# Two weight tiles side by side in the first stage of a layer kernel

**Profiler page.** One profiled execution on the slowest core, in us unless ns is written; L12 is line 12 of the kernel. 1 busy time (PEld: TensorE's weight loads), 2 busy tenths in 40 slices (PEclk: granted clock), 3 DMA queues, 4 the chain that ended last, 5 costly groups with the idle time before them and its releaser, 6 DMA issues. The chain is left out here.

```text
span 698.3 us, 18889 instructions; the slowest of 8 cores (684.9 to 698.3 us)
## 1 busy us (share of the span) xinstructions
PE 621.5 (89%) x8155; PEld 590.0 (84%) x8155; DVE 389.9 (56%) x795; ACT 252.8 (36%) x520; POOL 96.9 (14%) x176
## 2 busy tenths in 40 slices
PE   3689999999899998779888899787789999999994
PEld 3589999999899997778788899665579999999993
DVE  4775488788888723557566686274312355550033
ACT  5742154442543300324333334155514433231132
POOL 0000034345244510001221100200000011100000
PEclk9999999999999999899999999999889999999997
DMA  7621123444223327953432300120023998889831
GB/s 217 173 92 63 59 54 105 131 110 118 75 82 132 136 91 173 219 193 94 124 109 75 99 12 4 43 40 0 1 53 107 316 344 281 281 273 276 277 134 33
DMA packets 49555, 90.78 MB, mean 130 GB/s; under 512 B 8512, under 2 KB 30400, under 8 KB 49472
## 3 DMA queue, kind: packets, MB, share of 16 engines
q1 hardware_dynamic: 45504, 75.91, 37.2%
q0 software_dynamic: 3968, 13.66, 5.4%
HBM read 78.63 MB, written 10.92 MB: 128 GB/s over the span
## 5 line engine op out<-in xcount | busy, mean ns | idle before, releaser
L272 PE MATMUL fr_proj<-fr_Hh,fr_wh 128*128 128x344 f32 (+2 forms) x416 | 133.8, 322 | 1.8 <-DVE fr_cur L451 1.8
L272 PE MATMUL fr_proj<-fr_Hl,fr_wh 128*128 128x344 f32 (+2 forms) x416 | 131.5, 316 | 0.0
L272 PE MATMUL fr_proj<-fr_Hh,fr_wl 128*128 128x344 f32 (+2 forms) x416 | 131.4, 316 | 0.0
L1575 PE MATMUL tl_acc<-tl_xg,weights 128*128 128x136 f32 x704 | 82.5, 280 | 1.0 <-DMA weights<-dram_w_up 0.9
L1575 PEld LDWEIGHTS tl_acc<-tl_xg,weights 128*128 128x128 f32 x704 | 82.0, 190 | 1.4 <-ACT tl_ples L1626 1.0
L272 PEld LDWEIGHTS fr_proj<-fr_Hh,fr_wh 128*128 128x128 f32 x416 | 78.5, 189 | 4.8 <-issue 4.6
L272 PEld LDWEIGHTS fr_proj<-fr_Hl,fr_wh 128*128 128x128 f32 x416 | 78.4, 189 | 0.2
L272 PEld LDWEIGHTS fr_proj<-fr_Hh,fr_wl 128*128 128x128 f32 x416 | 78.4, 188 | 0.0
L1022 ACT ACTIVATE rc_z<-rc_lz 128x256 f32<-128x256 f32 x64 | 24.6, 384 | 74.1 <-DVE rc_um L961 68.4
L337 ACT ACTIVATE fr_wh<-fr_raw 128x1024 fp32r<-128x1024 f32 x21 | 22.2, 1058 | 66.0 <-PE fr_proj L272 59.6
L1575 PE MATMUL tl_acc<-tl_G,weights 128*128 128x134 f32 x352 | 41.6, 277 | 0.0
(11 more groups left out here) (316 smaller groups left out, 1231.1 us busy)
## 6 DMA issues: line engine op xcount, KB each, us to landing
weights<-dram_w_up SPq DMA_DIRECT2D x44, 512.0 KB, 5.8
fr_raw<-dram_w_in SPq DMA_DIRECT2D x26, 512.0 KB, 4.3
rc_chunk<-dram_rw SPq DMA_DIRECT2D x7, 1024.0 KB, 10.7
weights<-dram_w_down SPq DMA_DIRECT2D x16, 448.0 KB, 4.8
fr_X<-dram_xT SPq DMA_DIRECT2D x8, 515.0 KB, 5.6
weights<-dram_w_o SPq DMA_DIRECT2D x8, 512.0 KB, 9.8
weights<-dram_w_down SPq DMA_DIRECT2D x8, 512.0 KB, 4.7
weights<-dram_w_gate SPq DMA_DIRECT2D x8, 512.0 KB, 5.5
```

What stands on the lines that cost most here:

```text
L272: last = nc.tensor.matmul(proj[:, n % 4, 0:size], w[:, b, k], x[:, k, at:at + size], start=(k == 0 and q == 0), stop=(k == KD - 1 and q == 2))
L1575: last = nc.tensor.matmul(out, ring[:, n % W_RING, k], x, start=(k0 + k == 0), stop=(k0 + k == KTOTAL[kind] - 1))
```

**Timings so far.**

| what | value |
|---|---|
| median of 3 runs | 701.19 us |
| the profiled execution's own time | 700.42 us |
| its span on the slowest core (core 3) | 698.3 us |
| spans of the 8 cores | 684.9 to 698.3 us |
| TensorE (PE) busy | 621.5 us, 89% of the span |
| weight loads (PEld) busy | 590.0 us, 84% |
| VectorE (DVE) busy | 389.9 us, 56% |
| ScalarE (ACT) busy | 252.8 us, 36% |
| GpSimd (POOL) busy | 96.9 us, 14% |

**Task.**

```python
def _layer(x, pe, lp, lam_init, attend, shift0, wkv0, conv0):
    h = _rmsnorm(x, lp['g_mix_pre'])
    proj = h @ lp['w_in']                       # 1024 -> 3328
    q, k, v, pr = jnp.split(proj, IN_SPLITS, axis=-1)
    ...
    o_att = attend(q, k4, v, lam)
    o_rwkv, shift_new, wkv_new = _rwkv_group(pr, shift0, wkv0, lp)
    mix = jnp.concatenate([o_att.astype(x.dtype), o_rwkv], axis=-1) @ lp['w_o']
    x = x + _rmsnorm(mix, lp['g_mix_post'])
    f, conv_new = _conv_ffn(_rmsnorm(x, lp['g_ffn_pre']), conv0, lp)
    x = x + _rmsnorm(f, lp['g_ffn_post'])
    ...

def _rwkv_group(pr, prev, wkv0, lp):
    shifted = jnp.concatenate([prev[:, None, :].astype(pr.dtype), pr[:, :-1]], axis=1)
    m = pr + (shifted - pr) * lp['mu_shift']
    r, k, v, xw, xa, xg = jnp.split(m, SHIFT_SPLITS, axis=-1)
    w_log = -jax.nn.softplus(-(lp['w0'] + jnp.tanh(xw) @ lp['w2']).astype(f32)) - 0.5
    a = jax.nn.sigmoid((lp['a0'] + xa @ lp['a2']).astype(f32))
    g = (jax.nn.sigmoid(xg) @ lp['g2']).astype(f32)
    ...
```

**Change tried.** Tiles 24 and 16 stand at the head of the list and are multiplied together: in step k tile 24 takes slab k and tile 16 takes slab k - 1, in six banks (four of `proj`, two of `prep`). The mean is made behind them, in the two banks left, piece by piece, with a signal for each. Tile 25 takes a bank of the mean; the tiles from 20 on go round the four banks of `proj`. The second tile's weights are now fetched behind the first slab instead of the second, and rounded and split by ScalarE and VectorE between the first and the second slab.

```diff
--- before.py
+++ after.py
@@ -116,10 +116,11 @@
 Q_COLS = (LOC, L)
 
 
-TILES = (24, 25, 16, 20, 12, 17, 21, 13, 4, 5, 18, 22, 14, 6, 19, 23, 15, 7, 8, 0, 9, 1, 10, 2, 11, 3)
+TILES = (24, 16, 25, 20, 12, 17, 21, 13, 4, 5, 18, 22, 14, 6, 19, 23, 15, 7, 8, 0, 9, 1, 10, 2, 11, 3)
 SHIFTED = [t for t, tile in enumerate(TILES) if tile >= 12]
 
 SPLIT = [t for t, tile in enumerate(TILES) if 4 <= tile < 25]
+FIRST_FREE = 2 * len(FULL) + 1
 PIECES = ((0, 576), (576, TP - 576))
 REAL = (576, T - 576)
 NQ = 2 * NPAIR
@@ -190,6 +191,11 @@
         prep = kit.ps(ctx, "fr_prep", [P, 4, 512])
         pz, pq = prep[:, 0:2], prep[:, 2:4]
 
+
+        home = lambda n: proj[:, n] if n < 4 else prep[:, (0, 1, 3)[n - 4]] if n < FIRST_FREE else proj[:, (n - FIRST_FREE) % 4]
+
+        left = lambda n: n - FIRST_FREE + 1 if n < FIRST_FREE + 4 else n - 3
+
         sums, gates = (z[:, :, 0:2 * L].rearrange("p n (i t) -> p n i t", i=2) for z in (pz, pq))
         block = ctx.enter_context(nc.Block())
         two = lambda z: z.rearrange("p (n t) -> p n t", n=2)
@@ -223,7 +229,7 @@
                     sp.wait_ge(S["low"], k - 2)
                     sp.wait_ge(S["squared"], k - 2)
                 sp.dma_start(X[:, k % 3], x_view[:, k]).then_inc(loaded[k % 3], 16)
-                if k == 1:
+                if k == 0:
                     fetch(1)
             for dst, src in ((w2[0:64, :], "w2"), (w2[64:128, :], "a2"), (g2[:], "g2"), (blk[:], "blockones"), (reset[:], "reset")):
                 sp.dma_start(dst, a[src]).then_inc(S["const_in"], 16)
@@ -243,35 +249,45 @@
                     pe.wait_ge(S["local"], KD)
                     n = first_piece[t]
                     _, at, size = pieces[n]
-                    pe.wait_ge(S["evicted"], n - 3) if n >= 4 else None
+                    if n == FIRST_FREE - 1:
+                        pe.wait_ge(S["rooted"], 2)
+                    else:
+                        pe.wait_ge(S["evicted"], left(n))
                     for k in range(KD):
-                        last = nc.tensor.matmul(proj[:, n % 4, 0:size], raw[:, t % RAW, k], H[:, k, at - G_COLS[0]:at - G_COLS[0] + size],
+                        last = nc.tensor.matmul(home(n)[:, 0:size], raw[:, t % RAW, k], H[:, k, at - G_COLS[0]:at - G_COLS[0] + size],
                                                 start=(k == 0), stop=(k == KD - 1))
                     last.then_inc(S["multiplied"], 1)
                     return
                 b = sth[t] % 2
                 pe.wait_ge(S["residued"], sth[t] + 1)
-                if t == 0:
-
+                for n in range(first_piece[t], first_piece[t + 1]):
+                    _, at, size = pieces[n]
+                    pe.wait_ge(S["evicted"], left(n))
                     for k in range(KD):
-                        pe.wait_ge(S["low"], k + 1)
-                        for n in range(first_piece[1]):
+                        for q, (w, x) in enumerate(((wh, Hh), (wh, Hl), (wl, Hh))):
+                            last = nc.tensor.matmul(home(n)[:, 0:size], w[:, b, k], x[:, k, at:at + size],
+                                                    start=(k == 0 and q == 0), stop=(k == KD - 1 and q == 2))
+                    last.then_inc(S["multiplied"], 1)
+
+            def first_tiles():
+
+
+                for step in range(KD + 1):
+                    for t in range(2):
+                        k = step - t
+                        if k < 0 or k >= KD:
+                            continue
+                        if k == 0:
+                            pe.wait_ge(S["residued"], t + 1)
+                        if t == 0:
+                            pe.wait_ge(S["low"], k + 1)
+                        for n in range(first_piece[t], first_piece[t + 1]):
                             _, at, size = pieces[n]
                             for q, (w, x) in enumerate(((wh, Hh), (wh, Hl), (wl, Hh))):
-                                last = nc.tensor.matmul(proj[:, n, 0:size], w[:, 0, k], x[:, k, at:at + size],
+                                last = nc.tensor.matmul(home(n)[:, 0:size], w[:, t, k], x[:, k, at:at + size],
                                                         start=(k == 0 and q == 0), stop=(k == KD - 1 and q == 2))
                             if k == KD - 1:
                                 last.then_inc(S["multiplied"], 1)
-                    return
-                for n in range(first_piece[t], first_piece[t + 1]):
-                    _, at, size = pieces[n]
-                    if n >= 4:
-                        pe.wait_ge(S["evicted"], n - 3)
-                    for k in range(KD):
-                        for q, (w, x) in enumerate(((wh, Hh), (wh, Hl), (wl, Hh))):
-                            last = nc.tensor.matmul(proj[:, n % 4, 0:size], w[:, b, k], x[:, k, at:at + size],
-                                                    start=(k == 0 and q == 0), stop=(k == KD - 1 and q == 2))
-                    last.then_inc(S["multiplied"], 1)
 
             def split_product(dst, lhsT, rhs, width, sem):
                 for n in range(2):
@@ -283,6 +299,7 @@
                 p, h = q // 2, q % 2
                 cs = slice(p * P, (p + 1) * P)
                 if q == 0:
+                    pe.wait_ge(S["evicted"], FIRST_FREE)
                     pe.wait_ge(S["const_in"], 80)
                     pe.wait_ge(S["xw"], 1)
                     pe.wait_ge(S["xg2"], 1)
@@ -309,15 +326,16 @@
                     last = nc.tensor.matmul(gates[:, p // 2, p % 2], g2[:, p * P:(p + 1) * P], XG[:], start=True, stop=True)
                 last.then_inc(S["g"], 1)
 
-            for t in range(MT_IN):
+            first_tiles()
+            pe.wait_ge(S["summed"], KD)
+            pe.wait_ge(S["made"], 2)
+            for n, (at, size) in enumerate(FULL):
+                if n == 2:
+                    pe.wait_ge(S["rooted"], 1)
+                last = nc.tensor.matmul(prep[:, 2 + n % 2, 0:size], big[:, 0:P], acc[:, at:at + size], start=True, stop=True)
+                last.then_inc(S["mean"], 1)
+            for t in range(2, MT_IN):
                 products(t)
-                if t == 0:
-
-                    pe.wait_ge(S["summed"], KD)
-                    pe.wait_ge(S["made"], 2)
-                    for n, (at, size) in enumerate(FULL):
-                        last = nc.tensor.matmul(prep[:, n, 0:size], big[:, 0:P], acc[:, at:at + size], start=True, stop=True)
-                    last.then_inc(S["mean"], 1)
                 for q in range(NQ):
                     if Z_SLOT[q] == t:
                         first_products(q)
@@ -400,11 +418,11 @@
                 if k >= 2:
                     act.wait_ge(S["summed"], k - 1)
                 nc.scalar.activation(sq[:, k % 2], X[:, k % 3], ACT.Square).then_inc(S["squared"], 1)
-            round_up(1)
-            round_up(2)
-            act.wait_ge(S["mean"], 1)
+                if k == 0:
+                    round_up(1)
             for n, (at, size) in enumerate(FULL):
-                nc.scalar.activation(R[:, at:at + size], prep[:, n, 0:size], ACT.Sqrt, bias=epsc[:, 0:1]).then_inc(S["rooted"], 1)
+                act.wait_ge(S["mean"], n + 1)
+                nc.scalar.activation(R[:, at:at + size], prep[:, 2 + n % 2, 0:size], ACT.Sqrt, bias=epsc[:, 0:1]).then_inc(S["rooted"], 1)
             for t in range(MT_IN):
                 if t >= 2:
                     round_up(t + 1)
@@ -414,7 +432,7 @@
                     act.wait_ge(S["mixed"], 1)
                     nc.scalar.activation(X12[0:64, :], X12[0:64, :], ACT.Tanh).then_inc(S["xw"], 1)
                 if t == 3:
-                    act.wait_ge(S["mixed"], 2)
+                    act.wait_ge(S["mixed"], 3)
                     nc.scalar.activation(XG[:], XG[:], ACT.Tanh, scale=0.5).then_inc(S["xg1"], 1)
                 for q in range(NQ):
                     if Z_SLOT[q] + 1 == t:
@@ -448,7 +466,7 @@
                         dve.wait_ge(S["mixed"], nth[t] - 1)
                 else:
                     dst = kT[:, tile - 4, here] if 4 <= tile < 8 else vT[:, tile - 8, here] if tile >= 8 else qT[:, tile]
-                tt(dst, proj[:, n % 4, 0:size], R[:, here], ALU.mult).then_inc(S["evicted"], 1)
+                tt(dst, home(n)[:, 0:size], R[:, here], ALU.mult).then_inc(S["evicted"], 1)
 
             def mix(t):
 
@@ -569,14 +587,14 @@
                 else:
                     dve.wait_ge(S["summed"], k)
                     tt(acc[:], acc[:], sq[:, k % 2], ALU.add).then_inc(S["summed"], 1)
+                if k == 0:
+                    residue(1)
             ts(omu[:], mu, -1.0, 1.0, ALU.mult, ALU.add).then_inc(S["made"], 1)
             ts(hc[:, 0:4], param("w0", 4), 0.5, None, ALU.mult).then_inc(S["made"], 1)
             ts(hc[:, 4:8], param("a0", 4), 0.5, None, ALU.mult).then_inc(S["made"], 1)
             ts(hc[:, 8:12], param("k_a", 4), -1.0, 1.0, ALU.mult, ALU.add).then_inc(S["made"], 1)
```

(4 more changed lines are left out.)

**Predicted.** It took TensorE, hardly stopping from about 39 us, as the bound, so tile 20's start moves the end. Tile 20 0.6 us later plus up to 1.3 us of slow restart made 1 to 2 us later: 702.5 us, within 698.0 to 706.5.

**Effect.** New time over old: 1.0059, so slower.

Slower: 704.25 us (median of 14 runs) against 699.76 us (median of 14) of the kernel before, measured beside it; the ratio is 1.0059, its 95% interval 1.0035 to 1.0083, so 2.4 to 5.8 us more. The profiled execution took 703.53 us; its slowest core (core 7) has a span of 701.4 us.

The account below looks back on a forecast made before the run.

Parts of the forecast that it names:

- the pace of the slab stage: Slab stage: TensorE, with 144 products taking 22.5 us from 11.7 us, ends near 36.5 us instead of 31.8.
- the first reciprocal: Behind the slab stage: starts near 38.2 us instead of 36.0.
- the three reciprocals and evictions: Chain behind the mean: takes the same 8.4 us as before (36.0 to 44.4).
- 4.4 us more to tile 20's residue: From tile 24's last eviction to the next residue's end: about 4.4 us with tile 16's evictions, 4.2 before.
- tile 20 would start 0.6 us later than before: Start of the third full tile: near 51.0 us, from 38.2 + 8.4 + 4.4, against 50.4 before.
- the wait of about 10 us: Ahead of tile 20: TensorE idles about 10 us, with only tile 25, about 2 us, left behind the mean.
- the 11.4 us saved in tile 16: Tile 16's 72 products, 0.157 us each: their saving is spent in the longer slab stage and the new wait.
- the slow restart: TensorE at tile 20, after about 10 us idle: may cost another 1.3 us.
- the mean's products: Between slab stage and first reciprocal: all of the mean taken as 3.5 us.
- The step itself: Mean comes one bank at a time, so the first reciprocal no longer waits for all 3.5 us of it.
- The likeliest case: Whole kernel: time within 0.5% of before, chance 0.66; 702.5 us likeliest.
- a chance of 0.23: Whole kernel: slower by over 0.5%, chance 0.23.

**Why the prediction was right, and which term was too small.**

The main cause of the slowdown is a new wait. With tiles 24 and 16 multiplied side by side, nothing but tile 25 (2 us) is left to cover the norm's chain of reciprocals, evictions and mixing, and the residue of tile 20's weights, which VectorE makes and TensorE needs, stands at the end of that chain in VectorE's program. TensorE idles 10.1 us for it on every core and restarts at half the clock. Moving tile 20's rounding and residue ahead of the chain, and nothing else, turned the ratio from 1.0059 (1.0035 to 1.0083) into 0.9963 (0.9934 to 0.9993).

Point by point:

- The prediction said that TensorE would set the pace of the slab stage and end it near 36.5 us (its own terms, 11.7 + 22.5 + 2, give 36.2). It ended at 36.35 on the slowest core, at 35.7 to 38.0 on all.
- It put the first reciprocal at 38.2 us, the three reciprocals and evictions at 8.4 us, and 4.4 us more to tile 20's residue, hence tile 20 at 51.0. Measured: 37.8, 8.4, 4.4, and 50.7 on the slowest core, 51.1 as the mean of eight.
- It said that tile 20 would start 0.6 us later than before. It starts 0.8 us later (means of eight cores, 50.3 and 51.1).
- It named the wait of about 10 us and its reason, the places in the orders of ScalarE and VectorE. The wait is 10.1 us. Of the two, VectorE's place holds it: with the rounding alone moved ahead, the wait stayed at 10.1 us; with both moved, it was 0.3 us. The Trainium skill, "PSUM — Partial Sum Buffer", section "Engine vs sequencer instructions", says that the queues of ScalarE, VectorE and GpSimd are strictly first in, first out. The trace agrees: with the rounding alone moved ahead, the residue had its input ready at 35.8 us on core 7 and began at 50.4.
- It said that the 11.4 us saved in tile 16 are spent in the longer slab stage and in this wait. With tile 16 put back behind the mean, in the same banks and order, tile 20 started at 46.9 us with no wait, and the kernel took 0.9959 of the time before (0.9921 to 0.9997). So it is the pairing of the two tiles that costs, and not the banks, the list or the mean in pieces.
- The mis-sized term is the slow restart, put at 1.3 us with no row beside it. On core 7 the granted clock was 0.50 for 5.4 us, that is 1.2 GHz, after 10.1 us without products: 19 products took 5.4 us instead of 3.0, so 2.4 us. On the eight cores the loss was 1.5 to 3.1 us, 2.4 in the mean. The kernel before had stretches at 0.50 in this stage too, on six cores, but all ahead of its tile 20. From the start of tile 20 to the end of the stage the kernel now takes 2.2 us more than before (mean of eight cores), and with the 0.8 us ahead of it that makes 3.0 us, where the prediction had 1 to 2. The Trainium skill, "TensorE: Matmul & The Clock Gate", section "Loop structure matters more than you think", warns that TensorE goes cold in a loop with a long wait, there for a DMA, between products. The trace agrees, with the 0.50 behind a wait for VectorE. With the wait filled by idle products the clock stayed at 1.0, and the products of tile 20 came 0.16 us apart.
- A second size was read from a stretch at the lower clock. The prediction took the mean's products at 3.5 us from core 3 of the kernel before, where the granted clock was 0.50 at that moment; on six of the other cores they took 1.9 us. The step itself held: the first reciprocal starts 1.5 us behind the start of the mean on every core, where it was 4.2 us on core 3 and 3.6 in the mean of eight.
- The likeliest case was a change within 0.5% (chance 0.66), at 702.5 us with 698.0 to 706.5 as the range. The time, 704.25 us, is inside, and the direction of the sum was right. But the range also holds the 699.76 us of the kernel before, so being inside says little; the steps above are what bears the prediction out. It put the loss at 1.3 us over its 701.19 us, and the ratio makes it 4.1; the ratio lies just past the 0.5%, where the prediction had seen a chance of 0.23, and its interval reaches to either side of that line.

What stays open: whether the 2.4 us of the restart reach the end of the kernel. With idle products in the wait the stage was shorter from tile 20 on, on six cores, but the whole took 1.0068 (1.0029 to 1.0108): no gain that can be seen, and too wide to tell 1.004 from 1.006. The whole time rose by 2.4 to 5.8 us; the 3.0 us at the end of the stage lie in that interval.

**What to carry to other kernels.**

Work that seems only to stand in the way may be what covers a chain on other engines: before pulling it forward into idle time, find what ran beside it and what would be left to run there. When tiles are reordered, the helpers that prepare the next tile (rounding, residue, load) must be reordered with them in each engine's own program, since an operation whose input is long ready still waits for its place. And a wait of TensorE can cost more than its length where the clock falls: here 2.4 us more behind a wait of 10.1, up to the end of the stage.

**What the runs showed of the hardware.**

- A slow stretch followed an idle one of 3.0 us too, on seven of eight cores. With tile 20's split moved ahead, TensorE stopped on core 7 for 3.0 us at 52.9 us, and the granted clock was 0.98 in the window to 57.5 us and 0.81 in the next 8.5 us: the fall came behind the restart, not in the pause. On core 4 of the same execution it stayed at 1.00 through both windows, behind a pause of 3.0 us as well.
- A window's granted clock can read 1.00 where none was recorded. From 11.7 to 14.4 us the products of the changed kernel came 0.29 us apart on core 7, as at half the clock, while that window reads 1.00. But the window from 0 to 5 us, in which TensorE multiplied nothing, reads 1.00 too, and the kept trace has no clock record of that core before 15.2 us. So the 1.00 is no sign of the clock there, and the spacing is the only one. At tile 20's restart both are there and agree (0.29 us, 0.50). The two windows and three of the products, core 7:

```profile
0.00:5.00 5.00, 0.00 (x0) 0.00 (x0) 0.18 (x3) 1.28 (x1) 0.20 (x4) 1.00 0.55 143
11.70:14.40 2.70, 2.70 (x9) 2.43 (x9) 2.50 (x3) 2.70 (x4) 0.00 (x0) 1.00 0.57 179
```

```profile
12.65 0.49 PE L287 MATMUL fr_proj<-fr_Hh,fr_wh 128*128 128x344 f32 x1
12.94 0.49 PE L287 MATMUL fr_proj<-fr_Hl,fr_wh 128*128 128x344 f32 x1
13.23 0.49 PE L287 MATMUL fr_proj<-fr_Hh,fr_wl 128*128 128x344 f32 x1
```

- A duration taken as a baseline may hold a slow stretch. The same products of the mean took 3.52 us on core 3 of the kernel before, with the granted clock at 0.50 from 31.8 to 35.0 us, and 1.9 us on six of its other cores, on core 7 with the clock at 1.00.
